# Stick-breaking attention with queries on partitions and a reversed scan, in an eight-core hybrid decoder step

## The chip, the cores and the metric

The kernel is one program on all 8 NeuronCores of a Trainium2 chip, each with its own data. A core has TensorE (matmuls, written PE, with its weight loads PEld), VectorE (DVE), ScalarE (ACT), GpSimd (POOL), and the DMA queue of SyncE (SP). The metric is the device time of the slowest core, in microseconds, as the median over runs.

## What is computed

One decoder layer: adaLN conditioning, stick-breaking attention and gated linear attention (GLA) side by side, an output projection, a squared-ReLU MLP and a final norm. A prompt of 1,024 tokens is cut over the cores (128 queries each); each core also has one sample sequence with 8 new tokens and 1,024 cached ones. The change lies in the stick-breaking part:

```
z = einsum("bqhd,bkhd->bhqk", q, k) * (SB_HEAD_DIM ** -0.5) + bias
log_stay  = where(k_pos < q_pos, log_sigmoid(-z), 0)          # = -softplus(z)
log_after = cumsum(log_stay, axis=keys, reverse=True) - log_stay
w = where(k_pos < q_pos, exp(log_sigmoid(z) + log_after), 0)  # = exp(z - sum of softplus from this key on)
o = einsum("bhqk,bkhd->bqhd", w, v)
```

There are 8 heads of 64, all in fp32.

## The kernel before

The order of work is written out by hand. One list, `SCRIPT`, made of `early_script`, `attention_script` and `late_script`, is walked by every engine, and each engine acts on the steps that concern it, with semaphores between them. The early part loads weights, splits each fp32 weight panel into two fp32r parts (`w_hi` by ScalarE, `w_lo` by GpSimd or VectorE), and makes K, Q, V and the GLA inputs as "jobs" of 24 matmuls. The last 18 jobs (panels VG0, VG1) are spread over the attention: two in each of steps 0 to 3, one in each of steps 4 to 13. Behind a job stand the matmuls of the GLA state (`state`). From step 14 on no job is left; the GLA output (`gla_out`, line 913) lies behind the score of step 14.

The attention has 18 units (`NU`): 16 of the prompt, one for the sample's new tokens, one for its cached ones. A prompt unit is one block of 128 keys for 4 of the 8 heads. Keys are on partitions, the queries of the 4 heads along the free axis (512 columns). The key blocks run from the last to the first, since the sums go backwards. Z is three accumulator banks taken in turn. In step s:

- `score(s)` on TensorE (lines 687 to 713): a matmul that lays the bias (698), four matmuls of 128 columns (702); for the sample's cache 32 matmuls with 16 columns each (725).
- softplus on ScalarE in three passes (984 Abs, 986 Exp, 988 Ln), finished on VectorE (1177), which splits it into two fp32r parts (`pa_sh`, `pa_sl`; 1183, 1185).
- `weigh(s-2)`: TensorE subtracts the sums within the block with a triangular matrix (752) and adds the block's total to a bank CARRY (764, 765); ScalarE copies CARRY out (1094), VectorE adds it (1379), ScalarE takes the exponential (1099, or 1104 where there is no carry). The sample's 8 blocks are summed by more matmuls (756, 758).
- `values(s-3)`: four matmuls of the weights with V (777); for the sample's cache 32 of 16 columns (741).

TensorE does a step in the order job, state, values(s-3), score(s), sums of weigh(s-2). ScalarE does softplus(s), then the exponential of s-2. Cores mask key blocks that come after their queries with `valid`. Early on, the step `constants` (1206 to 1225) makes the bias rows on VectorE. When the cached pages have been used, their slots take panels of the output projection (`used`, 427). Behind the attention the output projection O0 begins (line 942), its GLA half first.

Of the kernel before, what the change touches and what calls it, by code (L numbers as in the profile page):

```python
# [24 lines left out]
P = 128  # L25
D = 1024
KD = D // P
TP = 1024
# [27 lines left out]
V_B, V_GMIX, V_GFFN, V_GFIN, V_GOUT = 0, 48, 56, 64, 72  # L56
NVEC = 73
# [66 lines left out]
NU = 2 * NBLK + 2  # L124
U_NEW, U_PAST = NBLK, NBLK + 1
# [7 lines left out]
def is_prompt(u):  # L133
    return u not in (U_NEW, U_PAST)


def of(u):

    return (0, NBLK - 1 - u) if u < U_NEW else (1, NBLK + U_PAST - u)


def has_carry(u):
    return is_prompt(u) and of(u)[1] < NBLK - 1


def valued(u):

    return u + 1 - (u >= U_NEW)


def sums_carry(u):

    return is_prompt(u) and of(u)[1] > 0


def carries(u):

    return sum(sums_carry(v) for v in range(u + 1))


def carry_copies(u):

    return sum(has_carry(v) for v in range(u + 1))


def extent(u):

    return (NEW, HEADS * NEW) if u == U_NEW else (P, 512)

# [6 lines left out]
def early_script():  # L176
# [4 lines left out]
    steps.append(("turn", 0))  # L181
# [4 lines left out]
    for j in range(JOBS_OF["VG0"][0]):  # L186
# [7 lines left out]
        if j % 12 == 11 and j // 12 + 1 < NADA // 4:  # L194
            steps.append(("turn", j // 12 + 1))
            if j // 12 + 1 == NADA // 4 - 1:
                steps.append(("mul2", 0))
# [18 lines left out]
def attention_script():  # L216

    steps, v = [("begin", 0)], 0
    for s in range(NU + 3):
        if 1 <= s <= NU:  # L220
            steps.append(("softplus", s - 1))
        if 2 <= s < NU + 2 and has_carry(s - 2):
            steps.append(("carry", s - 2))
# [6 lines left out]
        for at_step, name in ((1, "VG1"), (U_PAST + 2, "O0"), (U_PAST + 5, "O1")):  # L230
            if s == at_step:
                steps.append(("split", name))
        if s == NU - 1 - NEARLY:
# [9 lines left out]
        if s == NU + 1 - NEARLY:  # L243
            steps.append(("gla_scale", 1))
        if s == NU + 3 - NEARLY:
            steps.append(("gla_norm", 0))
        if s == max(NU, NU + 3 - NEARLY):
# [20 lines left out]
def build(nc):  # L268
# [85 lines left out]
    a_, w = att("pa_a", [P, 2, 512]), att("pa_w", [P, 2, 512])  # L354
    sh, sl = att("pa_sh", [P, 2, 512], F32R), att("pa_sl", [P, 2, 512], F32R)
    cs, vgr = att("pa_carry", [P, 512]), att("vg_ring", [P, 2, 256])
# [4 lines left out]
    on = at("gl_on", [P, GH, GV], F32, a_att + 18432)  # L361
# [1155 lines left out]
```

## Time and profile before

| | us |
|---|---|
| median of 3 runs | 597.75 |
| lowest, highest | 597.6, 601.65 |
| the profiled execution | 596.72 |
| span of its slowest core (7) | 595.0 |
| spans of the 8 cores | 583.8 to 595.0 |

| engine | busy us of the span | share |
|---|---|---|
| PE | 520.2 | 87% |
| PEld | 458.0 | 77% |
| DVE | 258.7 | 43% |
| ACT | 229.8 | 39% |
| POOL | 159.1 | 27% |

All profile rows are from one execution, on core 7 if nothing else is said, with times from the start of its span. A row of the timeline has start, duration, engine, line, operation, what it writes and reads, shapes (partitions x elements), the count, and in brackets how long the engine was idle before and what ended that. "PEclk" is TensorE's granted clock as a share of 2.4 GHz. An fp32 matmul shows as two instructions, so four of them are written x8. Durations of matmuls overlap, so the time from one start to the next start tells what a group costs.

### The profile page before, as it was taken

To read this page: it belongs to the slowest core of one execution; us is meant where nothing else is said; L and a number is where in the kernel's file an instruction comes from. 1 tells how busy PE (TensorE), PEld (TensorE's weight loads), DVE (VectorE), ACT (ScalarE), POOL (GpSimd) and SP (SyncE) were. 2 spreads that over 40 slices of the span, in tenths; PEclk is the share of its full clock that TensorE was granted. 3 is DMA by queue.
4 is the path that set the end of the run, shared out by engine and by line. 5 is a ranking of instruction groups with operands and counts; after the bars stand their busy time and mean duration, and the time that the engine had idled before them with its cause. 6 is when DMAs were issued, how large, how long until landed. Compare 5 with 4: busy or idle time off the path is not lost.

```text
span 595.0 us, 8529 instructions; the slowest of 8 cores (583.8 to 595.0 us)
## 1 busy us (share of the span) xinstructions
PE 520.2 (87%) x3678; PEld 458.0 (77%) x3678; DVE 258.7 (43%) x379; ACT 229.8 (39%) x354; POOL 159.1 (27%) x88
## 2 busy tenths in 40 slices
PE   0566979997999999779998999988796999989995
PEld 0205768886798999778988898966596999989994
DVE  1207793000011324611234212043575899989715
ACT  2106661201115412223344314157554665675503
POOL 3303263133200222452040003020062433357400
PEclk9856989999899999797998969579896999999998
DMA  8999318648322030061031010264063777768601
GB/s 234 336 318 311 93 68 299 262 156 278 142 72 72 1 141 1 1 209 41 1 89 55 1 70 1 72 171 183 1 206 134 256 257 267 234 232 273 251 2 39
DMA packets 15657, 86.69 MB, mean 146 GB/s; under 512 B 2153, under 2 KB 6650, under 8 KB 7938
## 3 DMA queue, kind: packets, MB, share of 16 engines
q1 hardware_dynamic: 13456, 81.73, 40.7%
q0 software_dynamic: 1280, 4.20, 2.4%
q8 instruction: 29, 0.48, 0.3%
q10 hardware_dynamic: 882, 0.21, 0.2%
q14 instruction: 10, 0.08, 0.0%
HBM read 84.75 MB, written 1.38 MB: 145 GB/s over the span
## 4 chain that ended last, share of the span: by engine, by line
PE 63%; DVE 16%; DMA 10%; issue 5%; ACT 4%; another core or an unknown queue 1%; SPq 0%; POOL 0%; DVEq 0%; ACTq 0%; POOLq 0%
PE psum L658 12%; DMA ada_whole_g<-ada 10%; PE psum L652 8%; PE psum L654 8%; PE psum L653 8%; PE psum L659 4%; DVE relu_squared L1433 3%; PE psum L702 3%; PE psum L828 3%; PE psum L777 2%; PE psum L752 2%; PE psum L741 2%; PE psum L725 2%; DVE hidden L1198 1%; PE psum L698 1%
## 5 line engine op out<-in xcount | busy, mean ns | idle before, releaser
L465 POOL TENSOR_TENSOR w_lo<-w_raw,w_hi 128x2048 fp32r<-128x2048 f32 (+1 forms) x26 | 123.6, 4757 | 320.7 <-ACT w_hi L1036 320.6
L652 PE MATMUL psum<-w_hi,hT 128*128 128x256 f32 (+3 forms) x360 | 108.4, 301 | 0.5 <-issue 0.4
L654 PE MATMUL psum<-w_hi,hT 128*128 128x256 f32 (+3 forms) x360 | 105.1, 292 | 1.0 <-issue 1.0
L653 PE MATMUL psum<-w_lo,hT 128*128 128x256 f32 (+3 forms) x360 | 105.2, 292 | 0.0
L1036 ACT CAST w_hi<-w_raw 128x2048 fp32r<-128x2048 f32 (+1 forms) x48 | 91.1, 1908 | 15.7 <-DMA w_raw<-wdown 13.7
L652 PEld LDWEIGHTS psum<-w_hi,hT 128*128 128x128 f32 (+1 forms) x360 | 67.6, 188 | 9.1 <-issue 7.0
L653 PEld LDWEIGHTS psum<-w_lo,hT 128*128 128x128 f32 (+1 forms) x360 | 67.7, 188 | 2.9 <-issue 1.0
L658 PE MATMUL psum<-h2T,w_hi 128*128 128x272 f32 x256 | 64.0, 346 | 5.8 <-POOL h2T L636 3.0
L654 PEld LDWEIGHTS psum<-w_hi,hT 128*128 128x128 f32 (+1 forms) x360 | 67.3, 187 | 1.9 <-issue 0.5
L465 DVE TENSOR_TENSOR w_lo<-w_raw,w_hi 128x2048 fp32r<-128x2048 f32 x22 | 63.6, 2910 | 6.1 <-ACT w_hi L1036 6.0
L658 PE MATMUL psum<-hidden,w_hi 128*128 128x272 f32 x256 | 60.9, 336 | 2.7 <-DVE relu_squared L1422 2.7
L659 PE MATMUL psum<-h2T,w_lo 128*128 128x136 f32 x256 | 59.1, 231 | 0.0
L659 PE MATMUL psum<-hidden,w_lo 128*128 128x136 f32 x256 | 58.0, 227 | 0.0
L658 PEld LDWEIGHTS psum<-h2T,w_hi 128*128 128x128 f32 x256 | 50.0, 195 | 6.7 <-issue 5.8
L659 PEld LDWEIGHTS psum<-h2T,w_lo 128*128 128x128 f32 x256 | 50.8, 198 | 0.0
L658 PEld LDWEIGHTS psum<-hidden,w_hi 128*128 128x128 f32 x256 | 48.2, 188 | 2.8 <-DVE relu_squared L1422 2.8
L659 PEld LDWEIGHTS psum<-hidden,w_lo 128*128 128x128 f32 x256 | 49.0, 191 | 0.0
L652 PE MATMUL psum<-hT,w_hi 128*128 128x344 f32 x96 | 33.7, 351 | 7.5 <-DVE kT L508 3.9
L984 ACT ACTIVATE pa_a<-psum 128x512 f32<-128x512 f32 (+1 forms) x18 | 10.4, 576 | 76.8 <-PE psum L702 54.8
L653 PE MATMUL psum<-hT,w_hi 128*128 128x344 f32 x96 | 32.1, 334 | 0.0
L654 PE MATMUL psum<-hT,w_lo 128*128 128x344 f32 x96 | 32.0, 333 | 0.0
L652 PEld LDWEIGHTS psum<-hT,w_hi 128*128 128x128 f32 x96 | 19.1, 199 | 13.0 <-issue 6.3
(283 smaller groups left out, 853.4 us busy)
## 6 DMA issues: line engine op xcount, KB each, us to landing
ada_whole_g<-ada SPq DMA_DIRECT2D x9, 2048.0 KB, 8.7
w_raw<-wup SPq DMA_DIRECT2D x16, 1024.0 KB, 5.6
w_raw<-wdown SPq DMA_DIRECT2D x16, 1024.0 KB, 5.4
w_raw<-win SPq DMA_DIRECT2D x11, 1024.0 KB, 8.1
xT_raw<-xT SPq DMA_DIRECT2D x3, 1376.0 KB, 40.8
w_whole<-ada SPq DMA_DIRECT2D x2, 2048.0 KB, 22.7
w_raw<-wout SPq DMA_DIRECT2D x4, 1024.0 KB, 4.8
ada_whole_k<-ada SPq DMA_DIRECT2D x1, 2048.0 KB, 31.3
```

Source lines behind the costliest of these rows:

```text
L465: eng.tensor_tensor(lo[s][:, 0:size_of(n)], raw[s][:, 0:size_of(n)], hi[s][:, 0:size_of(n)], ALU.subtract).then_inc(s_loP if lo_on_pool(n) ...
L652: pe.matmul(out, w_hi, x_hi, start=(k == 0), stop=False)
L653: pe.matmul(out, w_hi, x_lo, start=False, stop=False)
L654: return pe.matmul(out, w_lo, x_hi, start=False, stop=last)
L658: pe.matmul(out[:, 0:2 * NO], w_hi, x, start=start, stop=False, skip_group_check=True)
L659: return pe.matmul(out[:, 0:NO], w_lo, x[:, 0, :], start=False, stop=stop, skip_group_check=True)
L702: last = pe.matmul(z[:, p * P:(p + 1) * P], kT[HALF[g], p, j * P:(j + 1) * P], qT[HALF[g], p, 0:P], start=False, stop=True, skip_group_che ...
L725: last = pe.matmul(z[:, c:c + 16], pages[:, j, p, :], qbd[:, p, :], start=False, stop=True, skip_group_check=True)
L741: last = pe.matmul(z[:, p * 16:(p + 1) * 16], pages[:, j, p, :], w[:, U_PAST % 2, c:c + 16], start=False, stop=(j == NBLK - 1), skip_group ...
L828: last = pe.matmul(bank[2 + i // 4 % 2][q:q + 8, :], cpad[:, k, i % 4, :], wk[:, k, :], start=(i % 4 == 0 and k < 4), stop=(i % 4 == 3 and ...
L1036: act.copy(hi[SLOT[i]][:, 0:size_of(i)], raw[SLOT[i]][:, 0:size_of(i)]).then_inc(s_hi, 1)
L1433: dve.scalar_tensor_tensor(out=tmp[:, q % 2], in0=tmp[:, q % 2], scalar=0.0, in1=tmp[:, q % 2], op0=ALU.max, op1=ALU.mult).then_inc(s_t2, 1)
```

## The change

A unit is now one head with half of the keys (512). The 128 queries are on the partitions and the keys along the free axis. The units of the prompt run in groups of four: the two heads of a pair with the late half of the keys, then the same with the early half. Unit 8 (`U_LATE`) and unit 9 (`U_EARLY`) are the sample, with its heads and new tokens on partitions, 32 for each pair of heads.

- The score is one matmul of 512 columns; the bias enters through the operand `bias_of` of the ScalarE and VectorE passes; the causal mask is one matmul of 128 columns in the late halves. The sample's scores are four matmuls of 512 columns for each half, each to its own 32 partitions.
- The sums of softplus are one scan of VectorE along the reversed free axis. The late half's last value is kept in `edge` and begins the early half. The triangular matmuls, CARRY and its copy, and the fp32r split go.
- Weights have queries on partitions, but the value matmul needs keys there. So TensorE transposes them in four pieces (`turn`) into the single bank TB, and ScalarE and VectorE take turns in copying them to `wT`. Values run for two units at once, in every other step.
- The sample's new tokens get a few small operations (`new`, `new_turn`) in steps 8 and 9, its output one transpose (`out_turn`) in step 13; all go through TB.
- V panels are multiplied with `valid` as they are copied out of the accumulator.
- The bias rows and other constants are no longer made.

```
-    for s in range(NU + 3):
-        if 1 <= s <= NU:
-            steps.append(("softplus", s - 1))
-        if 2 <= s < NU + 2 and has_carry(s - 2):
-            steps.append(("carry", s - 2))
+    for s in range(NU + 4):
...
+        if s in (U_LATE, U_LATE + 1):
+            steps.append((("new", "new_turn")[s - U_LATE], 0))
+        if s == U_EARLY + 4:
+            steps.append(("out_turn", 0))
+        if 0 <= s - 2 < NU:
+            steps.append(("turn", s - 2))
...
-        if s >= 3:
-            steps.append(("values", s - 3))
+        if s >= 3 and s % 2 == 0:
+            steps.append(("values", s - 4))
         if s < NU:
             steps.append(("score", s))
-        if 0 <= s - 2 < NU:
-            steps.append(("weigh", s - 2))
-        if s == NU - NEARLY:
+        if 0 <= s - 1 < NU:
+            steps.append(("weigh", s - 1))
+        if s < NU:
+            steps.append(("sum", s))
...
+TURNS = [("turn", u) for u in range(U_LATE - 2)] + [("new", 0)] + [("turn", U_LATE - 2), ("new_turn", 0)]
+TURNS += [("turn", u) for u in range(U_LATE - 1, U_EARLY + 2)] + [("out_turn", 0)] + [("turn", u) for u in range(U_EARLY + 2, NU)]
+def taken_by_act(i):
+    return TURNS[i][0] == "turn" and i % 2 == 0
...
+        if n in ("V0", "V1") and i < NBLK:
+            ok = valid[:, i:i + 1]
+            if evacuated_by_act(j):
+                eng.activation(dest, src, ACT.Copy, scale=ok).then_inc(s_evA, 1)
+            else:
+                eng.tensor_scalar(dest, src, ok, None, ALU.mult).then_inc(s_evD, 1)
...
+                n = turn_in_z(u) - 3
+                if n == SV:
+                    pe.wait_ge(s_so2, 1)
+                elif n >= 0:
+                    pe.wait_ge(s_xx, n + 1 - (n > SV))
...
+                    last = pe.matmul(z, qT[HALF[h], p, 0:P], kT[HALF[h], p, b * 512:(b + 1) * 512], start=True, stop=(b == 0),
+                                     skip_group_check=True)
+                    if b == 1:
+                        last = pe.matmul(z[:, 512 - P:512], ident16, causal16, start=False, stop=True, skip_group_check=True)
...
+                    for q in range(NPAIR):
+                        last = pe.matmul(z[q * QUAD:(q + 1) * QUAD, :], qbd[:, q, :], pages[:, j:j + 4, q, :], start=True, stop=True,
...
-                    pe.matmul(CARRY, negones, both[0], start=first, stop=False, skip_group_check=True)
-                    pe.matmul(CARRY, negones, both[1], start=False, stop=True, skip_group_check=True).then_inc(s_cy, 1)
...
+            def turn(kind, u):
+                i = TURNS.index((kind, u))
+                if i > 0:
+                    turn_copied(pe, i - 1)
+                if kind == "turn":
+                    pe.wait_ge(s_w, u + 1)
+                    for c in range(4):
+                        last = pe.transpose(TB[:, c * P:(c + 1) * P], a_[:, u % 2, c * P:(c + 1) * P], ident)
...
+                        for h in range(2):
+                            c = (2 * p + h) * HD
+                            last = pe.matmul(O[HALF[h], p * P:(p + 1) * P], V[:, 4 * b + j, c:c + HD], wT[:, (u + h) % 3, j * P:(j + 1) * P],
+                                             start=(u == 0 and j == 0), stop=(b == 0 and j == 3), skip_group_check=True)
...
-                elif step == "carry":
-                    act.wait_ge(s_cy, carries(i - 1))
-                    at_least(act, s_xx, carry_copies(i - 1))
-                    act.copy(cs, CARRY).then_inc(s_cc, 1)
...
+                    act.wait_ge(s_xx, i + 1)
+                    act.activation(a_[:, i % 2], a_[:, i % 2], ACT.Exp).then_inc(s_w, 1)
...
+            def relu(u):
+                dve.wait_ge(s_pa, 3 * u + 1)
+                dve.tensor_scalar(r_[:, u % 2], Z[turn_in_z(u) % 3], bias_of(u), 0.0, ALU.add, ALU.max).then_inc(s_re, 1)
+            def backwards(t):
+                return t[:, ::-1]
+            def scan(u):
+                sums = r_[:, u % 2]
+                i = 2 if not is_prompt(u) else of(u)[2]
                 dve.wait_ge(s_pa, 3 * u + 3)
-                dve.scalar_tensor_tensor(out=av, in0=z, scalar=0.0, in1=av, op0=ALU.max, op1=ALU.add).then_inc(s_sp, 1)
-                dve.wait_ge(s_sp, u + 1)
-                at_least(dve, s_y, u if u == U_PAST + 1 else u - 1)
-                at_least(dve, s_cy, carries(u - 2))
-                if is_prompt(u):
-                    ok = valid[:, of(u)[1]:of(u)[1] + 1]
-                    dve.tensor_scalar(hv, av, ok, None, ALU.mult).then_inc(s_sh, 1)
-                    dve.wait_ge(s_sh, u + 1)
-                    dve.scalar_tensor_tensor(out=lv, in0=av, scalar=ok, in1=hv.bitcast(F32), op0=ALU.mult, op1=ALU.subtract).then_inc(s_sl, 1)
+                dve.wait_ge(s_re, u + 1)
+                if is_late_half(u):
+                    before = 0.0
+                    if u == U_LATE:
+                        dve.wait_ge(s_nd, 3)
+                        before = rn_s[:, 0:1]
                 else:
-                    dve.tensor_copy(hv, av).then_inc(s_sh, 1)
-                    dve.wait_ge(s_sh, u + 1)
-                    dve.tensor_tensor(lv, av, hv, ALU.subtract).then_inc(s_sl, 1)
+                    dve.wait_ge(s_ed, sum(is_late_half(v) for v in range(u)))
+                    before = edge[:, i:i + 1]
+                dve.tensor_tensor_scan(backwards(sums), backwards(a_[:, u % 2]), backwards(sums), before, ALU.add, ALU.add).then_inc(s_sc, 1)
+                dve.wait_ge(s_sc, u + 1)
+                if is_late_half(u):
+                    dve.tensor_copy(edge[:, i:i + 1], sums[:, 0:1]).then_inc(s_ed, 1)
+                dve.scalar_tensor_tensor(out=a_[:, u % 2], in0=Z[turn_in_z(u) % 3], scalar=bias_of(u), in1=sums, op0=ALU.add,
+                                         op1=ALU.subtract).then_inc(s_xx, 1)
...
-                    dve.wait_ge(s_bias, 16)
-                    dve.tensor_copy(bhi, bsb).then_inc(s_br, 1)
-                    dve.wait_ge(s_br, 1)
-                    dve.tensor_tensor(bsb, bsb, bhi.bitcast(F32), ALU.subtract).then_inc(s_br, 1)
-                    dve.wait_ge(s_br, 2)
-                    for r in range(0, P, 32):
-                        g = r // 64
-                        src = (bhi.bitcast(F32) if r % 64 == 0 else bsb)[r:r + 1]
-                        heads = src.rearrange("o (a h) -> o a h", h=2)[:, :, g:g + 1].to_broadcast([1, NPAIR, P])
-                        dve.tensor_copy(by_pair(bias[r:r + 1]), heads).then_inc(s_br, 1)
-                        if g == 0:
-                            dve.tensor_copy(bias_s[r:r + 1].rearrange("o (h q) -> o h q", h=HEADS),
-                                            src.rearrange("o (h q) -> o h q", q=1).to_broadcast([1, HEADS, NEW])).then_inc(s_br, 1)
```

The first place is TensorE in step 4, from the value matmuls to the first matmul of the next job. Before (`pa_w` are the weights, `bias_rows` the bias, `pa_sh` and `pa_sl` the two parts of softplus):

```order
L777 MATMUL psum<-pa_w,v 64x128 [waits weights_made]
L777 MATMUL psum<-pa_w,v 64x128 x3
L698 MATMUL psum<-bias_rows,ones_r 128x512 [waits weights_made]
L702 MATMUL psum<-qT,kT 128x128 x4
L752 MATMUL psum<-pa_sh,negtri 128x512 [waits softplus_lo]
L752 MATMUL psum<-pa_sl,negtri 128x512
L764 MATMUL psum<-pa_sh,negones 128x512 [waits carry_copied]
L765 MATMUL psum<-pa_sl,negones 128x512
```

After (`pa_a` are the weights of the unit before, with queries on partitions; the last row is the next job's first matmul):

```order
L758 MATMUL psum<-pa_wT,v 64x128 [waits turned_copied_by_dve,turned_copied_by_act]
L758 MATMUL psum<-pa_wT,v 64x128 x7
L714 MATMUL psum<-kT,qT 128x512 [waits exponent_made]
L717 MATMUL psum<-causal_143,ident_142 128x128
L736 MATMUL psum<-ident,pa_a 128x128 [waits weights_made,turned_copied_by_act]
L736 MATMUL psum<-ident,pa_a 128x128 x3
L670 MATMUL psum<-w_hi_53,hT 128x256 [waits job_out_by_dve,panel_lo_by_pool]
```

Behind the score now stand the transposes of the unit before it, which wait for its weights, and the next job stands behind them.

The second place is ScalarE in the same part of the program, from the softplus of a unit to that of the next. Before:

```order
L984 ACTIVATE pa_a<-psum 128x512 [waits softplus_lo,scored]
L986 ACTIVATE pa_a<-pa_a 128x512 [waits softplus_act]
L988 ACTIVATE pa_a<-pa_a 128x512 [waits softplus_act]
L1099 ACTIVATE pa_w<-pa_w,invalid_bias 128x512 [waits carry_added]
L1094 COPY pa_carry<-psum 128x512 [waits carry_added,carry_summed]
```

After (the last row is the copy of transposed weights out of TB):

```order
L980 ACTIVATE pa_a<-psum,bsb 128x512 [waits turned,scored]
L982 ACTIVATE pa_a<-pa_a 128x512 [waits softplus_act]
L984 ACTIVATE pa_a<-pa_a 128x512 [waits softplus_act]
L1097 ACTIVATE pa_a<-pa_a 128x512 [waits exponent_made]
L537 COPY pa_wT<-psum 128x512 [waits turned]
```

The exponential keeps its place behind the softplus of a later unit; that unit is now the next one, and before it was the one after the next.

## Rows read from the trace of the kernel before

**Rows 1.** Chain that ended last: start us, us, engine, tile, line, count.
```profile
268.82 0.53 PE psum L698
...
305.20 0.89 PE psum L702 x8
...
311.50 0.89 PE psum L702 x8
...
340.36 10.34 PE psum L725 x64
...
364.40 1.86 PE psum L756 x14
...
371.32 10.57 PE psum L741 x64
...
430.01 1.09 PE psum L777 x8
```

**Rows 2.** Stretches: busy of PE, PEld, DVE, ACT, POOL; PEclk; DMA share; GB/s.
```profile
300.00:340.00 40.00, 38.44 (x279) 33.62 (x278) 15.56 (x27) 17.65 (x33) 7.58 (x8) 0.96 0.19 54
372.00:400.00 28.00, 26.10 (x135) 22.26 (x135) 5.52 (x10) 7.80 (x12) 2.38 (x1) 0.67 0.37 111
```

**Rows 3.** Waits, 264 to 445 us: total us, times, longest us.
```profile
PE psum L777 <- ACT pa_w L1099: 7.5, 5, 1.8
```

**Rows 4.** Timeline of TensorE: from a job's first matmul to the next one's.
```profile
276.99 0.38 PE L652 MATMUL psum<-w_hi,hT 128*128 128x256 f32 x1
...
280.39 0.50 PE L698 MATMUL psum<-bias_rows,ones_r 64*128 64x512 f32 x1
...
281.72 0.39 PE L652 MATMUL psum<-w_hi,hT 128*128 128x256 f32 x1
```

**Rows 5.** Chain again: pieces whose form the change uses, and the GLA output.
```profile
161.03 1.83 PE psum L828 x16
...
401.73 1.14 PE psum L921 x8
...
405.69 1.17 PE psum L930 x16
...
422.31 0.64 PE psum L936 x4
```

**Rows 6.** Timeline of all engines: from a score's end to the next value matmuls.
```profile
409.13 0.50 PE L752 MATMUL psum<-pa_sh,negtri 128*128 128x512 f32 x1
...
409.23 0.60 ACT L984 ACTIVATE pa_a<-psum 128x512 f32<-128x512 f32 x1 [2.02 <-PE psum L702]
...
409.90 0.69 DVE L1379 TENSOR_TENSOR pa_w<-psum,pa_carry 128x512 f32<-128x512 f32 x1 [6.18 <-PE psum L752]
409.93 0.39 PE L765 MATMUL psum<-pa_sl,negones 128*128 128x512 f32 x1
...
411.06 0.71 ACT L1099 ACTIVATE pa_w<-pa_w,invalid_bias 128x512 f32<-128x512 f32 x1
...
411.82 0.87 PE L777 MATMUL psum<-pa_w,v 128*64 128x128 f32 x6 [1.51 <-ACT pa_w L1099]
```

**Rows 7.** Groups of VectorE: the scan that is there (busy us, mean ns, idle before).
```profile
L1321 DVE TENSOR_TENSOR_SCAN gl_bc<-log_decayT 128x128 f32<-128x128 f32 x2 | 0.8, 402 | 0.0
```

**Rows 8.** Stretches of 2 us after two waits (columns as in rows 2).
```profile
396.00:398.00 2.00, 2.00 (x9) 1.57 (x8) 0.69 (x1) 1.54 (x1) 0.38 (x1) 0.50 1.04 270
420.00:422.00 2.00, 2.00 (x6) 1.39 (x6) 0.51 (x1) 1.60 (x3) 0.00 (x0) 0.50 0.00 0
```

**Rows 9.** A stretch of core 0 (columns as in rows 2).
```profile
410.00:420.00 10.00, 7.78 (x27) 5.49 (x26) 4.01 (x10) 3.50 (x4) 0.00 (x0) 0.50 0.00 0
```

**Rows 10.** Timeline: two casts for bias rows, and TensorE behind them.
```profile
82.97 4.56 DVE L1224 CAST bias_rows_new<-bsb 1x64 fp32r<-1x64 f32 x1
87.56 4.74 DVE L1222 CAST bias_rows<-bsb_hi 1x512 fp32r<-1x512 f32 x1
...
93.45 0.36 PE L658 MATMUL psum<-hT,w_hi 128*128 128x272 f32 x1 [1.10 <-DVE kT L508]
```

More of the change, by code:

```diff
@@ L133, in is_prompt, with is_late_half, turn_in_z, takes @@
 def is_prompt(u):
-    return u not in (U_NEW, U_PAST)
+    return u not in (U_LATE, U_EARLY)
 def of(u):
[L139 to L168, printed above, removed]
+    i = u if u < U_LATE else u - 2
+    return i // 4, 1 - i // 2 % 2, i % 2
+def is_late_half(u):
+    return u == U_LATE or (is_prompt(u) and of(u)[1] == 1)
+def turn_in_z(u):
+    return u if u <= U_EARLY else u + 1
+TURNS = [("turn", u) for u in range(U_LATE - 2)] + [("new", 0)] + [("turn", U_LATE - 2), ("new_turn", 0)]
+TURNS += [("turn", u) for u in range(U_LATE - 1, U_EARLY + 2)] + [("out_turn", 0)] + [("turn", u) for u in range(U_EARLY + 2, NU)]
+def taken_by_act(i):
+    return TURNS[i][0] == "turn" and i % 2 == 0
+def takes(i):
+    return sum(taken_by_act(k) == taken_by_act(i) for k in range(i + 1))
 SPLIT_AT = [("K0", 3, "QG"), ("K0", 4, "K1"), ("K1", 0, "RG0"), ("K1", 3, "G"), ("G", 1, "Q0"), ("G", 5, "V0"), ("V0", 2, "Q1"),
@@ L767, in values @@
-            def values(u):
-                if u == U_PAST:
-                    for j in range(NBLK):
-                        values_past(j)
-                if not is_prompt(u):
-                    return
-                pe.wait_ge(s_w, u + 1)
-                g, j = of(u)
-                for p in range(NPAIR):
-                    h = 2 * p + g
-                    last = pe.matmul(O[HALF[g], p * P:(p + 1) * P], V[:, j, h * HD:(h + 1) * HD], w[:, u % 2, p * P:(p + 1) * P],
-                                     start=(j == NBLK - 1 and p == 0), stop=(j == 0), skip_group_check=True)
+            def turn(kind, u):
[6 more added lines that the diff above has]
+                        last = pe.transpose(TB[:, c * P:(c + 1) * P], a_[:, u % 2, c * P:(c + 1) * P], ident)
+                elif kind == "new":
+                    pe.wait_ge(s_qb, 2)
+                    for q in range(NPAIR):
+                        last = pe.matmul(TB[q * QUAD:(q + 1) * QUAD, 0:NEW], qbd[:, q, :], kT[:, q, TP:T], start=True, stop=True,
+                                         skip_group_check=True)
+                elif kind == "new_turn":
+                    pe.wait_ge(s_na, 4)
+                    last = pe.transpose(TB[0:NEW, 0:P], an, ident)
+                else:
+                    pe.wait_ge(s_so2, 1)
+                    last = pe.transpose(TB[:, 0:P], out_rows, ident)
+                last.then_inc(s_tt, 1)
```

287 lines of the change are left out of this document (136 added, 151 removed).

## The prediction

> **What bounds the kernel now.** I read the page first, then the chain of work that ended last, then the busy time by stretches, and the timeline where the attention runs. The change touches the attention stage, from the first score at 268.8 us to the last value matmuls at 431.1 us [rows 1]: 162.3 us of 595. In the chain nearly every piece there is TensorE work: score matmuls (four of 128 columns, written "x8"), two matmuls for the sums, value matmuls. A step with one projection panel job takes 6.3 us (score at 305.20, next at 311.50). The sample's cached keys and values stand out: 10.3 and 10.6 us of matmuls with only 16 columns each, and 1.9 us of sums between them. From 300 to 340 us TensorE is busy for 38.4 of 40 us [rows 2]: it is the bound there. From 372 to 400 us its mean granted clock is 0.67, so half-speed work (1.2 instead of 2.4 GHz) is the second cost. It waits little: 7.5 us in the whole stage for ScalarE's exponential, all in the last steps, where no jobs are left to cover it [rows 3].
>
> **TensorE work taken away.** A job with its state matmuls is 3.4 us (276.99 to 280.39) and bias plus score 1.33 us (280.39 to 281.72) [rows 4]; 16 jobs (54.4 us) lie inside the stage in both kernels, and the gated attention's output (401.73 to 406.86, with its transposes 5.8 us, [rows 5]) too. Before, the rest is 16 scores x 1.33 = 21.3; the sums matmuls, 1.1 us for four (409.13 to 410.2, [rows 6]) in 14 units and 0.55 in two = 16.5; values 16 x 1.09 = 17.4; the sample 10.3 + 0.5 (bias) + 1.9 + 1.3 (the other sums) + 1.0 + 10.6 + 0.7 (its new tokens) = 26.3. Together 81.5.
>
> After: a score is one matmul of 512 columns of the same type, 0.9 us by the four of 128 that took 0.89 [rows 1], and 0.2 for a mask of 128 columns on every other pair of units: 16.0. Four transposes per unit, 0.64 us by the four of the gated output [rows 5]: 18 x 0.65 = 11.7. Values for a pair of units alternate between the two column halves, as the 8 matmuls of line 930 did in 1.17 us [rows 5]: 8 x 1.17 = 9.4. The sample's scores are four matmuls of 512 columns, each in its own 32-column strip. The matmuls of line 828 have that form: 8 of 512 columns in 1.83 us [rows 5], where 4,096 columns one after another would be 8 x 0.9 = 7.2. So 0.92 us for each half, 1.8 for both. Its values are 32 matmuls of 128 columns in the same four strips: between 1.8 us (again 4,096 columns) and 7 us (one after another); I take 3, near the row of the same form. Its new tokens are some 1.1 us. Together 43.0, so 38.5 us of TensorE work go. The largest parts are the sample (26.3 to 5.9) and the sums (16.5 to nothing).
>
> The Trainium skill, "TensorE: Matmul & The Clock Gate", section "LDWEIGHTS (loading the stationary operand)", says that a weight load costs by its columns and not by its rows. By that rule the sample's loads fall from 128 columns to 32, and the value term would stay near its lower end, 1.8 instead of my 3. No row of before has a load of 32 columns.
>
> **Waits put in.** This is the term that decides. In the order of the changed kernel TensorE computes the score of unit s and then at once the transposes of unit s-1; only after these come the job, the state and the values. The transposes wait for the exponential of s-1. ScalarE has that exponential behind the three softplus passes of unit s, and these wait for the score that TensorE has just ended. So each step has a closed loop: score, three passes, exponential, transposes. The same four ScalarE passes stand in the trace: the score ended as line 752 began at 409.13, Abs began at 409.23, the exponential at 411.06, and TensorE went on at 411.82 [rows 6]: 2.7 us. Before, other sums matmuls (1.1 us) or a job (3.4 us) lay behind a score, which is why [rows 3] holds only 7.5 us. Now the job is queued behind the waiting transposes and covers nothing. 14 steps (2 to 15) have this loop: 14 x 2.7 = 37.8. Step 16 is covered by the gated output's 5.1 us.
>
> Three steps wait longer: the sample's new tokens (two) and its output (one) pass through the one transpose bank, and VectorE frees it only after it has finished its scan and subtraction for the unit just scored. VectorE needs one 128-element scan of 0.40 us [rows 7] four times over, at most 1.6, and two passes over 512 elements at 0.69 [rows 6] behind the third softplus pass at 2.0 us: some 4.5 instead of 2.7, so 3 x 1.8 = 5.4. The next score after the sample's values waits 0.6 for a copy. At the end nothing covers the chain softplus, scan 1.6, subtraction 0.7, exponential 0.7, copy 0.6: with the last loop 6.3. Waits together 50.1, against 7.5 before. VectorE itself has 1.6 + 3 x 0.7 = 3.7 us of work in a step of 8, so it is hidden in the others.
>
> At equal speed the stage after is the work 54.4 + 5.8 + 43.0 = 103.2 plus 50.1 = 153.3 us. The stage before is 54.4 + 5.8 + 81.5 = 141.7 plus 7.5 = 149.2, and the remaining 13.1 us of its 162.3 are half-speed work.
>
> **Clock.** The sparse groups of 16 columns are gone, and so is the low clock around them. But waits also bring the clock down: after a wait of 1.5 us at 395.3, TensorE ran at 1.2 GHz for some 6 us, after 1.7 us at 417.4 for some 4 (a row from each stretch in [rows 8]), and after three other waits of 1.1 to 1.8 us it did not. That is 10 us at half speed from five waits, 1 us lost for each. Core 0 stayed at 0.50 throughout 410 to 420 [rows 9] with waits of that size. The new waits are 1.5 to 2 times as long, and 15 of them: I take 2 us each, 30 us, with 0.5 (clock nearly held) and 3 (most of the stage at half speed) as bounds, so 7 to 45.
>
> The same page, section "Part 4: PE-mode transpose", says that transposes do not count as TensorE activity for the clock as matmuls do. By that rule each of these waits would look 0.65 us longer to the clock. No row here has transposes apart from other matmuls, so it stands as a rival.
>
> **Constants.** Early in the kernel VectorE makes bias rows; two of these small casts took 4.56 and 4.74 us while GpSimd worked, and the key copy behind them was late for TensorE by 1.1 us [rows 10]. They are removed: -1.1 us. Value panels are now masked as they leave the accumulator, one pass in place of one pass: nothing. The transfers keep their order; the key-page slot is freed at the same step, and the output projection's first panel is needed more than 10 us later: nothing.
>
> **The sum.** Stage 153.3 + 30 = 183.3, against 162.3: +21.0; constants -1.1: +19.9. The profiled execution took 596.7 us, 1.0 below the median of the three runs. 596.7 + 19.9 + 1.0 = 617.6. **I predict 617 us.**
>
> **Rivals.**
> - *The loops cost clock and work as above:* 617, its own range 604 (1 us per wait) to 633 (3 us). Chance 0.66.
> - *The clock holds.* The work gone (38.5 us) is real, the jobs between the waits are dense, and the waits alone do not lower it. Then the stage is 153.3 and the kernel 153.3 - 162.3 - 1.1 = -10.1: 587.6, faster. It decides below 0.7 us lost per wait, since 15 x 0.7 takes back the 10. For it: three of five waits left the clock alone. Against it: these waits were shorter. Between it and the first lie the cases around no change. Chance 0.20 for all with up to 0.9 us per wait.
> - *Transposes do not hold the clock up,* so most of the stage is at half speed: 3 us per wait or more, 633 to 640. Chance 0.09. This is the skill's rule above, taken as a mechanism of this kernel.
> - *The strips do not run side by side:* the sample's scores +5.4, values +4: 627. [rows 5] speak against it: 0.03.
> - *VectorE becomes the bound:* a reversed scan four times as slow as the forward one (6.4 us) would add about 2 us per step, 645. Nothing in the trace shows a reversed scan; 0.02.
>
> **How the numbers follow.** A measurement of this kernel can tell about 1% from no change, that is 591.8 to 603.7. Faster by more takes less than 0.3 us of clock per wait: half of the second case, 0.09. Within 1%: the rest of that case and the low edge of the first, 0.15. Slower: 0.76. The range leaves out the fully held clock below and the slowest cases above: 597 to 636.
>
> **What the changed profile would show.** TensorE's transposes idle before them by 2.5 to 2.8 us, some 14 times, released by ScalarE's exponential; no such wait before step 2 or at the gated output. TensorE busy time in the stage lower in spite of half-speed stretches; the sample's scores near 1 us per half. Granted clock in the stage of about 0.75 to 0.8, with short stretches of 0.50 after waits. The scan between 1.1 and 1.6 us. If the transposes hardly wait, or wait and the clock stays at 1.00, the prediction is wrong; if the waits are there and the stage is under 165 us, only the clock term is.

## The result and the profile after

| | before | after |
|---|---|---|
| median, us (runs) | 599.7 (4) | 617.45 (4) |
| lowest, highest | 597.6, 619.33 | 614.99, 620.84 |
| the profiled execution | 596.72 | 616.31 |
| span of its slowest core | 595.0 (core 7) | 614.4 (core 3) |

The changed kernel is slower: its ratio to the kernel before is 1.033, with a 95% interval of 1.0208 to 1.0451. The predicted 617 us was met. The two profiled spans differ by 19.4 us. Medians here are over all runs, ratios over the runs outside a slower state in which one die shows a lower clock, and where a profile fell into that state a core of the other die is shown.

The page of the changed kernel, slowest core: busy time of the engines, the granted clock in 40 slices, and the shares of the chain that ended last.

```profile
PE 502.9 (82%) x3515; PEld 430.8 (70%) x3515; DVE 260.5 (42%) x381; ACT 231.4 (38%) x353; POOL 157.0 (26%) x82
...
PEclk9976978999999999899788778765588999979998
...
PE 61%; DVE 14%; DMA 11%; ACT 9%; issue 4%; SPq 1%; POOL 0%; DVEq 0%; POOLq 0%; ACTq 0%
```

TensorE is busy for 17 us less than before, and the kernel is still 19 us longer. The clock row sags from slice 20 to slice 29, within the attention (slices 18 to 30). ScalarE has 9% of the chain, where it had 4% before.

The attention stage as one stretch of each kernel, from the first score to the first matmul of O0 (columns as in [rows 2]); before:

```profile
268.80:431.10 162.30, 152.72 (x996) 131.59 (x994) 49.37 (x86) 64.48 (x126) 21.27 (x11) 0.86 0.19 61
```

After, and then four parts of it:

```profile
265.60:447.26 181.66, 134.07 (x831) 100.62 (x831) 63.80 (x98) 65.95 (x125) 23.25 (x13) 0.74 0.17 60
...
265.00:286.00 21.00, 18.01 (x130) 14.01 (x129) 6.85 (x11) 7.90 (x12) 5.87 (x3) 1.00 0.19 72
299.40:306.20 6.80, 5.34 (x25) 3.57 (x26) 2.36 (x3) 1.87 (x4) 0.00 (x0) 0.50 0.00 0
306.20:313.10 6.90, 4.19 (x36) 2.87 (x34) 2.75 (x5) 2.83 (x5) 4.71 (x4) 0.99 0.40 118
405.20:447.26 42.06, 33.38 (x155) 20.79 (x155) 18.18 (x29) 22.25 (x52) 4.75 (x2) 0.50 0.33 123
```

So the stage went from 162.3 to 181.7 us. TensorE sits idle for 181.7 - 134.1 = 47.6 us of it, where it was 162.3 - 152.7 = 9.6 us before, and its mean clock fell from 0.86 to 0.74. Up to 405 us the low clock comes in eleven stretches of 3 to 7 us, some 51 us together. Each begins during a wait of TensorE or within 1.5 us of its end, as the one at 299.4 does. From 405.2 us to the end of the stage it is a single stretch of 42 us.

The waits of TensorE after, 260 to 455 us, which answer to [rows 3]:

```profile
PE psum L736 <- ACT pa_a L1097: 33.6, 13, 2.7
PE psum L736 <- DVE new_sums L1368: 4.4, 1, 4.4
PE psum L736 <- DVE sample_out L537: 4.1, 1, 4.1
PE psum L744 <- ACT new_a L1092: 2.8, 1, 2.8
PE psum L736 <- DVE new_wT L537: 1.4, 1, 1.4
PE psum L758 <- ACT pa_wT L537: 0.8, 1, 0.8
```

Line 736 is the transposes and line 1097 the exponential. Of the 13 waits of the first row, twelve are 2.6 to 2.7 us long and one, at the end, is 1.2. One loop as the chain shows it (start, us, engine, tile, line), first at full speed in step 2 and then in a step where the clock had fallen:

```profile
284.58 1.07 PE psum L714 x2
285.67 0.70 ACT pa_a L980
286.39 0.64 ACT pa_a L982
287.07 0.51 issue
287.59 0.62 ACT pa_a L1097
288.34 0.63 PE psum L736 x4
...
298.18 0.70 ACT pa_a L980
298.90 0.64 ACT pa_a L982
299.56 0.63 ACT pa_a L984
300.19 0.53 ACT pa_a L1097
300.86 1.08 PE psum L736 x4
```

From the score's end at 285.65 to the transposes at 288.34 it is 2.7 us: Abs, Exp, Ln and the exponential of the unit before, which VectorE had made ready long ago. In the second step the four transposes take 1.08 us and not 0.63: they come behind a wait and run at 1.2 GHz.

### The profile page after: what moved, and what is told of

It reads as the page before. It is cut to its first block, busy times and chain, and to the rows that moved or that the text cites. A ratio compares the mean times of both kernels' runs of the same rounds, so it can differ in the third digit from the quotient of the medians.

```text
span 614.4 us, 8231 instructions; the slowest of 8 cores (600.2 to 614.4 us)
## 1 busy us (share of the span) xinstructions
PE 502.9 (82%) x3515; PEld 430.8 (70%) x3515; DVE 260.5 (42%) x381; ACT 231.4 (38%) x353; POOL 157.0 (26%) x82
## 4 chain that ended last, share of the span: by engine, by line
PE 61%; DVE 14%; DMA 11%; ACT 9%; issue 4%; SPq 1%; POOL 0%; DVEq 0%; POOLq 0%; ACTq 0%
PE psum L676 12%; DMA ada_whole_g<-ada 11%; PE psum L670 9%; PE psum L671 9%; PE psum L672 9%; PE psum L677 4%; PE psum L714 3%; DVE relu_squared L1435 3%; PE psum L825 3%; PE psum L736 3%; PE psum L758 2%; ACT pa_a L980 2%; ACT pa_a L982 2%; ACT pa_a L984 1%; DVE hidden L1199 1%
## 5 line engine op out<-in xcount | busy, mean ns | idle before, releaser
L670 PE MATMUL psum<-w_hi,hT 128*128 128x256 f32 (+3 forms) x360 | 114.4, 318 | 0.0
L671 PE MATMUL psum<-w_lo,hT 128*128 128x256 f32 (+3 forms) x360 | 110.2, 306 | 0.0
L672 PE MATMUL psum<-w_hi,hT 128*128 128x256 f32 (+3 forms) x360 | 109.7, 305 | 0.0
L1032 ACT CAST w_hi<-w_raw 128x2048 fp32r<-128x2048 f32 (+1 forms) x48 | 91.2, 1907 | 20.5 <-DMA w_raw<-wdown 16.4
L670 PEld LDWEIGHTS psum<-w_hi,hT 128*128 128x128 f32 (+1 forms) x360 | 72.0, 200 | 7.3 <-issue 5.3
L671 PEld LDWEIGHTS psum<-w_lo,hT 128*128 128x128 f32 (+1 forms) x360 | 72.0, 200 | 2.1
L672 PEld LDWEIGHTS psum<-w_hi,hT 128*128 128x128 f32 (+1 forms) x360 | 71.6, 199 | 1.9
L466 DVE TENSOR_TENSOR w_lo<-w_raw,w_hi 128x2048 fp32r<-128x2048 f32 x22 | 60.8, 2777 | 12.2 <-ACT w_hi L1032 12.2
L676 PE MATMUL psum<-hidden,w_hi 128*128 128x272 f32 x256 | 63.5, 345 | 2.7 <-DVE relu_squared L1424 2.7
L676 PEld LDWEIGHTS psum<-h2T,w_hi 128*128 128x128 f32 x256 | 50.1, 196 | 6.6 <-issue 5.6
L736 PE MATMUL psum<-ident,pa_a 128*128 128x128 f32 x72 | 17.4, 389 | 43.5 <-ACT pa_a L1097 33.6
L736 PEld LDWEIGHTS psum<-ident,pa_a 128*128 128x128 f32 x72 | 11.4, 196 | 51.1 <-issue 37.9
L670 PE MATMUL psum<-hT,w_hi 128*128 128x344 f32 x96 | 35.1, 365 | 7.2 <-DVE kT L516 4.0
L980 ACT ACTIVATE pa_a<-psum,bsb 128x512 f32<-128x512 f32 x16 | 11.0, 688 | 59.9 <-PE psum L714 33.7
L671 PE MATMUL psum<-hT,w_hi 128*128 128x344 f32 x96 | 33.4, 348 | 0.0
```

The lines of the kernel that those rows point to most:

```text
L466: eng.tensor_tensor(lo[s][:, 0:size_of(n)], raw[s][:, 0:size_of(n)], hi[s][:, 0:size_of(n)], ALU.subtract).then_inc(s_loP if lo_on_pool(n) ...
L670: pe.matmul(out, w_hi, x_hi, start=(k == 0), stop=False)
L671: pe.matmul(out, w_hi, x_lo, start=False, stop=False)
L672: return pe.matmul(out, w_lo, x_hi, start=False, stop=last)
L676: pe.matmul(out[:, 0:2 * NO], w_hi, x, start=start, stop=False, skip_group_check=True)
L736: last = pe.transpose(TB[:, c * P:(c + 1) * P], a_[:, u % 2, c * P:(c + 1) * P], ident)
```

## The experiments

All but the seventh are edits of the changed kernel (617.45 us). Each is compared with runs of the kernel before on its own chip, whose medians lay between 599.5 and 601.5 us. A ratio is always to the kernel before.

**1. The V matmuls ahead of the transposes in TensorE's order.** This undoes the place of the wait and nothing else: the job is in front of the waiting instruction again.

```
     for s in range(NU + 4):
+        for _ in range(2 if s < NEARLY else 1):
+            ...
         if s in (U_LATE, U_LATE + 1):
             steps.append((("new", "new_turn")[s - U_LATE], 0))
         if s == U_EARLY + 4:
             steps.append(("out_turn", 0))
         if 0 <= s - 2 < NU:
             steps.append(("turn", s - 2))
-        for _ in range(2 if s < NEARLY else 1):
-            ...
```

> The steps of the transposes (and those of the sample's new tokens) stand behind the job and its state instead of ahead of them; the same work otherwise. Theory (the new closed loop is what costs: 2.7 us of wait in each of 14 steps, and half-speed work after the waits): the 12 waits of steps 2 to 13 are covered by a job of 3.4 us, so TensorE's idle time before the transposes falls by some 32 us, and most of the half-speed work goes too: 560 to 575 us, faster than the kernel before. Rival (the work itself grew, or the clock falls for its own reasons): 605 us or more, since no work is removed.

Measured: 572.61 us, ratio 0.949 (0.9366 to 0.9612). The stage of its slowest core, and TensorE's wait for the exponential:

```profile
270.70:403.80 133.10, 113.18 (x833) 82.96 (x831) 65.18 (x97) 65.82 (x125) 21.65 (x12) 0.87 0.20 72
```

```profile
PE psum L736 <- ACT pa_a L1097: 12.7, 5, 3.2
```

With the same instructions in another order, the stage is 48.6 us shorter than in the changed kernel. Idle time is 19.9 us in place of 47.6. The busy time of the same 833 matmuls (831 recorded after) is 113.2 in place of 134.1: those 21 us are clock. Of the five waits that are left, three of 2.7 us and one of 1.3 are in steps that have no job. The fifth, of 3.2 us, is in a step with a job in which ScalarE's Abs began only at 314.96 us, 5 us after its score; the profile names nothing on this core that it waited for.

**2. The exponential ahead of the softplus on ScalarE.** TensorE's order is that of the change. The loop is opened at its other end: the transposes no longer wait for a ScalarE that is busy with the new scores.

```
-        if s < NU:
-            steps.append(("score", s))
         if 0 <= s - 1 < NU:
             steps.append(("weigh", s - 1))
         if s < NU:
+            steps.append(("score", s))
+        if s < NU:
             steps.append(("sum", s))
```

> Only the place of one step: ScalarE takes the exponential of unit s-1 ahead of the softplus of unit s. Theory: the transposes of s-1 find their weights ready when the score of s has ended, in the steps with jobs and in those without: the waits nearly vanish (under 10 us of 40 left), the granted clock of the stage rises from 0.74 to 0.9 or more, and the time is 550 to 570 us. Rival (the wait only moves, from the exponential to VectorE's scan and subtraction): TensorE then waits as long for the same transposes, and the time stays at 605 to 617 us.

Measured: 577.48 us, ratio 0.954 (0.9475 to 0.9607). That is 7.5 us above the upper end of what was expected. The stage, an early stretch and a late one, and the waits:

```profile
271.10:409.80 138.70, 119.12 (x833) 87.66 (x831) 66.43 (x97) 66.01 (x125) 23.20 (x12) 0.81 0.20 69
...
298.00:325.00 27.00, 22.19 (x173) 16.37 (x174) 16.20 (x24) 14.16 (x25) 9.32 (x8) 0.99 0.28 79
378.00:410.00 32.00, 27.89 (x132) 17.74 (x133) 17.21 (x27) 18.59 (x49) 4.24 (x2) 0.51 0.34 130
```

```profile
PE psum L736 <- DVE new_sums L1368: 4.3, 1, 4.3
PE psum L736 <- DVE sample_out L537: 4.1, 1, 4.1
...
PE psum L736 <- ACT pa_a L1097: 3.3, 2, 2.1
PE psum L744 <- ACT new_a L1092: 2.3, 1, 2.3
```

The wait for the exponential went from 33.6 us to 3.3, so it was the ScalarE queue and not the exponential's own data. What I had missed: the three long steps of the sample stay as they are, and the clock is at 0.51 in the late stretch although nearly all waits are gone there (27.9 of 32 us busy). The half speed sets in at 378.9 us, behind the wait of 2.1 us, and lasts to the end of the stage. So these waits are not needed to keep TensorE at half speed once it is there.

**3. More TensorE work behind the score.** Two matmuls of 512 columns whose result nobody reads go ahead of the transposes in steps 2 to 15. They take 1.9 us of each wait of 2.7.

```
     for s in range(NU + 4):
+        if 2 <= s < 16:
+            steps.append(("fill", s))
...
+                elif step == "fill":
+                    ...
+                    for _ in range(2):
+                        pe.matmul(b, ident, kT[:, 0, 0:512], start=True, stop=True, skip_group_check=True)
```

> Ahead of the transposes in steps 2 to 15, TensorE does two more matmuls of 512 columns (1.75 us at full speed, 3.5 at half) whose result nobody reads; the wait itself stays. Theory (about 25 us of the loss are half-speed work that the waits cause): the granted clock of the stage rises from 0.74 to above 0.9 and the time falls to 590 to 603 us, though TensorE has 25 to 30 us more work. Rival (the clock is not a matter of the waits): the clock stays near 0.75, the extra work at half speed overruns the wait by 0.8 us, and the time is 617 to 630 us.

Measured: 591.86 us, ratio 0.986 (0.9802 to 0.9914). The stage:

```profile
273.30:428.90 155.60, 133.41 (x889) 89.02 (x887) 64.88 (x97) 65.73 (x125) 22.28 (x12) 0.93 0.18 62
```

The loop is as long as it was, and TensorE has about 27 us more to do (14 times 1.9), yet the kernel is 26 us faster. Nothing but the clock can give that: it is 0.93 over the stage, against 0.74. Without the added matmuls the busy time is 133.4 - 27 = 106 us; the same instructions took 134 us in the changed kernel. So the clock cost the changed kernel about 28 us against this run. This run isn't at full speed either: 0.93 over 155.6 us is some 22 us at half speed, in which 8 to 10 us more are lost (an estimate: about half of the 19 us of busy time there). Against full speed the clock cost the changed kernel some 36 us, and its work is some 98 us.

**4. The same with transposes.** Eleven transposes of 128 columns stand where the two matmuls stood.

```
-                    for _ in range(2):
-                        pe.matmul(b, ident, kT[:, 0, 0:512], start=True, stop=True, skip_group_check=True)
+                    for c in range(11):
+                        pe.transpose(b[:, c % 4 * P:(c % 4 + 1) * P], kT[:, 0, 0:P], ident)
```

> The run with more matmuls in the loop (591.9 us) again, but what stands ahead of the transposes of steps 2 to 15 is eleven transposes of 128 columns in place of the two matmuls of 512 columns: by the row of four transposes, 0.63 us at full speed, that is 1.7 us of TensorE, as before, and their result is read by nobody. Theory (TensorE keeps its speed through any instruction that keeps it busy, transposes too): as with the matmuls, 588 to 600 us. Rival (transposes don't count for the granted clock): TensorE falls to half speed as in the changed kernel, the added work takes up to twice as long and comes on top of part of the waits: 617 to 640 us.

Measured: 595.03 us, ratio 0.994 (0.9894 to 0.9977). The stage and a part of it; then two groups of the timeline of TensorE that follow one another:

```profile
270.20:426.00 155.80, 125.16 (x987) 96.41 (x985) 65.22 (x98) 65.93 (x125) 22.37 (x12) 0.93 0.18 63
...
290.00:330.00 40.00, 32.87 (x257) 25.64 (x256) 15.18 (x21) 14.65 (x25) 8.51 (x8) 1.00 0.20 54
```

```profile
334.64 1.42 PE L917 MATMUL psum<-ident,kT 128*128 128x128 f32 x11
335.99 0.25 PE L742 MATMUL psum<-kT,q_new_by_head 128*32 128x8 f32 x8
```

The eleven took 1.35 us from start to start, somewhat less than intended. They held the clock just as the matmuls did: 1.00 from 290 to 330 us and 0.93 over the stage. The rival in which transposes don't hold the clock falls. The Trainium skill, "TensorE: Matmul & The Clock Gate", section "Part 4: PE-mode transpose", says that they don't count as activity for the clock as matmuls do; for this fp32 form the runs show otherwise, and the measurement decides.

**5. A longer loop through ScalarE.** Two copies of 512 columns more ahead of each exponential.

```
                 elif step == "weigh":
                     act.wait_ge(s_xx, i + 1)
+                    for n in range(2):
+                        ...
+                        act.copy(spare, a_[:, i % 2]).then_inc(s_more, 1)
                     act.activation(a_[:, i % 2], a_[:, i % 2], ACT.Exp).then_inc(s_w, 1)
```

> Two copies more of 512 columns on ScalarE ahead of each exponential (some 1.2 us per unit), into a tile that nobody reads. Theory (the loop score, softplus, exponential, transposes is closed in each step): 14 waits and the last steps grow by 1.2 us each, about 20 us, and the clock falls somewhat further: 635 to 650 us. Rival (the loop is not closed, another engine sets the pace): under 622 us.

Measured: 628.43 us, ratio 1.047 (1.041 to 1.0523), 11 us more than the changed kernel and 7 less than the lower end expected.

```profile
269.50:464.80 195.30, 132.36 (x832) 101.86 (x830) 64.38 (x97) 85.65 (x161) 22.07 (x11) 0.77 0.14 49
```

```profile
PE psum L737 <- ACT pa_a L1102: 48.8, 13, 3.9
```

The waits are 15 us longer in sum (48.8 against 33.6, line 737 being the transposes here), and idle time with them, 62.9 against 47.6 us. But the busy time is 132.4 against 134.1: waits of 3.9 us cost no more clock than those of 2.7. I had expected the clock to fall further, and it did not.

**6. A longer path through VectorE.** Two copies of 512 columns more between scan and subtraction, so that VectorE's part of a unit is 1.4 us longer.

```
                 dve.wait_ge(s_sc, u + 1)
+                for n in range(2):
+                    ...
+                    dve.tensor_copy(spare, Z[turn_in_z(u) % 3]).then_inc(s_more, 1)
```

> The changed kernel with two copies of 512 columns more on VectorE in every unit, between the reversed scan and the subtraction, of scores into a tile that nobody reads (result nobody needs). At the rows of 512-column copies and subtractions on VectorE (about 0.7 us each) that is 1.4 us more in each of 18 units. Theory (the loop closes over ScalarE and TensorE; VectorE's part of a unit runs behind the V matmuls and is on the path only at the sample steps and at the end): 4 to 6 of the 18 units feel it, so 6 to 8 us, some of it doubled where TensorE then falls to half speed: 621 to 628 us. Rival (VectorE is the bound of the loop): every unit feels it, 18 x 1.4 = 25 us, so 638 us or more.

Measured: 618.88 us, ratio 1.029 (1.0196 to 1.0393). That is 1.4 us above the changed kernel at 23 us more of VectorE in the stage (86.9 in place of 63.8), and less than either theory gave. The stage, and three of TensorE's waits, in its slowest core:

```profile
270.73:455.86 185.13, 129.33 (x833) 97.11 (x831) 86.89 (x133) 65.82 (x125) 22.33 (x12) 0.77 0.14 52
```

```profile
PE psum L737 <- ACT pa_a L1098: 37.6, 14, 5.9
PE psum L737 <- DVE new_sums L1373: 5.7, 1, 5.7
PE psum L737 <- DVE sample_out L538: 5.5, 1, 5.5
```

The two waits at the sample steps grew by the 1.3 and 1.4 us that the copies take (from 4.4 and 4.1), so that part of the path is as I had it. The wait for the exponential grew in one place alone, to 5.9 us: there ScalarE and VectorE both stood idle for some 3 us after the score, for something that the profile does not name and that is not the copies. Idle time in all is 55.8 us against 47.6, some 5 us of it from the copies; but the busy time is 129.3 against 134.1 at a clock of 0.77, which hides it. That the time hardly rose is therefore in part luck of the clock. VectorE does not bound this kernel: the loop's waits stay at 2.7 us.

**7. The kernel before, with the loop closed.** The layout is all that of before; only the job stands behind the value matmuls, so that nothing lies between the sums and the values of the next step.

```
-        for _ in range(2 if s < NEARLY else 1):
-            ...
         for at_step, name in ((1, "VG1"), (U_PAST + 2, "O0"), (U_PAST + 5, "O1")):
             ...
         if s >= 3:
             steps.append(("values", s - 3))
+        for _ in range(2 if s < NEARLY else 1):
+            ...
         if s < NU:
             steps.append(("score", s))
```

> The kernel before the change with one edit in its order of steps: the V matmuls of a step stand behind the value matmuls, so that the value matmuls come right after the sums that their exponential needs, as the transposes do in the changed kernel. All of the layout is that of before. Theory (the time is lost to a loop over TensorE, VectorE and ScalarE that closes without V matmuls in it, whatever the layout): sums to values is a subtraction and an exponential, about 1.6 us of wait in some 11 to 14 of the steps, and about as much again to the clock that falls: 617 to 632 us. Rival (it is the transposes and the layout that cost, not where the wait stands): 605 us or less.

Measured: 621.38 us, ratio 1.034 (1.019 to 1.0484). On core 5 of its profile, and then on core 5 of the kernel before, TensorE's wait of line 777 (values) for the exponential:

```profile
PE psum L777 <- ACT pa_w L1099: 18.3, 13, 1.7
```

```profile
PE psum L777 <- ACT pa_w L1099: 7.8, 6, 1.8
```

The stage of the same core, with the loop closed and then before:

```profile
264.38:438.41 174.03, 152.21 (x996) 128.97 (x994) 51.05 (x87) 64.45 (x126) 22.22 (x12) 0.89 0.19 65
```

```profile
261.05:421.92 160.87, 151.19 (x996) 129.40 (x994) 49.38 (x86) 64.37 (x126) 21.26 (x11) 0.88 0.18 60
```

So the order alone makes the kernel before as slow as the changed one. Its value matmuls wait 13 times for 1.4 us, as [rows 6] would have it (1.51 there). These waits, with the three others there are for line 1104, are 14 us more than before, and the stage is 13 us longer at the same busy time and the same clock. The half of the theory that put as much again to the clock failed: waits of 1.5 us cost next to none here, where those of 2.7 us in the changed kernel did cost clock. The span of core 5 is 16.4 us longer in all; 3.3 of them lie ahead of the stage, and why was not looked into.

**8. Both orders together.**

> The changed kernel with both orders of the two runs before: the V matmuls ahead of the transposes in TensorE's order, and the exponential of the unit before ahead of the softplus of this one on ScalarE. Theory (only the wait of the transposes and the clock that falls with it were lost; each edit takes one part): more than either alone (572.6 and 577.5 us) but far less than the sum of 44.8 and 40 us, because each alone leaves only about 16 us (first order) or 7 us (second) of that wait: 555 to 568 us. Rival (both take the same wait, and what is left is work and the steps at the samples): 569 to 577 us.

Measured: 567.21 us, ratio 0.946 (0.9363 to 0.9553), at the upper end of what was expected.

```profile
264.40:393.40 129.00, 115.71 (x833) 83.45 (x831) 66.19 (x97) 66.02 (x125) 21.65 (x12) 0.86 0.24 74
...
371.00:404.00 33.00, 29.25 (x161) 22.21 (x159) 14.18 (x30) 14.71 (x34) 5.84 (x2) 0.56 0.15 51
290.00:340.00 50.00, 44.70 (x357) 33.33 (x356) 26.18 (x41) 23.46 (x43) 7.72 (x8) 1.00 0.22 64
```

```profile
PE psum L736 <- ACT pa_a L1097: 3.3, 3, 1.8
```

Only 13.3 us of the 129 are idle now. The clock is no better than in the first run (0.86 and 0.87): it is 1.00 from 290 to 340 us, where each step has V matmuls, and 0.56 from 371 to 404 us, where none has. The half speed begins behind the wait of 1.8 us, at 362.5, and lasts to the end of the stage.

**9. The V matmuls spread further.** The eighth version with `NEARLY = 2` in place of 4, so jobs last to step 15.

> The version with both orders (567.2 us), with two V matmul jobs a step only in the first 2 steps in place of 4, so that jobs last until step 15 and the state, the output and the norm of the linear attention stand two steps later. In the trace of that version TensorE is at half speed from 371 to 404 us with 26 us of work in it, which is the steps without V matmuls. Theory (a V matmul job in a step keeps the clock up): a third of the half-speed stretch goes, 4 to 6 us faster: 560 to 564 us. Rival (the linear attention's norm and output come later and are waited for at the end of the stage): 567 to 575 us.

Measured: 564.83 us (5 runs, 564.0 to 567.0; the kernel before 599.6 beside it).

```profile
270.50:397.20 126.70, 113.97 (x833) 82.52 (x831) 65.94 (x97) 66.28 (x125) 21.37 (x11) 0.87 0.21 76
...
371.00:397.00 26.00, 22.39 (x124) 14.78 (x124) 13.56 (x23) 15.64 (x44) 0.00 (x0) 0.61 0.49 201
```

The stage is 2.3 us shorter and the time 2.4 us lower than in the eighth run, between the two expectations and with overlapping runs, so whether spreading helps stays open. By its median it is the fastest version measured, some 35 us below the kernel before.

## Why the prediction came out

Taken by its steps, in the order of the sum:

- **The waits (50.1 us) were right in place, number and length.** The loop is 2.7 us as read from [rows 6], in the eleven steps foretold that have nothing longer; the second run shows that it is the queue behind softplus that makes it, the seventh that it costs the kernel before as well. The three longer steps, put at 4.5 us each, were 4.4, 4.1 and 2.8 + 1.4. The end was sized too large: 6.3 us foretold, 4.7 there (2.7, 1.2 and 0.8), since the GLA's transposes and the values of the pair before, both at half speed, covered some of it. Idle time in all was 47.6 us.
- **The work.** 833 matmul records in place of 996, and at nearly full clock about 106 us (third and fourth run), which at full speed is some 98 (an estimate, third run) where 103.2 was foretold. Single terms were off in both directions. The score is 1.05 to 1.07 us and not 0.9. A pair's values are 0.87 to 1.03 in place of 1.17. The sample's scores were 1.04 per half (0.92), and its values 1.88 + 0.40 for the new tokens' part (3 foretold for the cached ones).
- **The scan** took 1.23 to 1.28 us for 512 elements, inside the bound of 1.6 and proportionally less than [rows 7].
- **The clock (30 us) is the term whose model failed, and its size was near by luck.** It cost some 36 us by the third run's estimate, 6 more than foretold, and the work was some 5 less than foretold: the two misses cancel in the sum. The mean of 0.74 is just under the 0.75 to 0.8 foretold. The failed step is the price per wait, "2 us each" for 15 waits alike. Up to 405 us it is about right: in the eleven stretches at half speed TensorE is busy for some 44 us and so loses some 20, in twelve steps with a long wait, of which only the first is not followed by such a stretch. From 405.2 us on it is not: three waits of 2.7 us and one of 1.2 stand in 42 us at 0.50, in which TensorE is busy for 33.4 us and loses some 16. The GLA output there takes 9.2 us (417.7 to 426.9), where it had 5.1 before. Nor does the price follow the length of the wait: waits of 3.9 us cost no more than those of 2.7 (fifth run), and those of 1.5 us next to nothing (seventh run), where [rows 8] had been read as 1 us for each.

  What the runs show in its place: a wait of 2.7 us nearly always brings half speed and one of 1.5 us seldom does; full speed is back within 3 to 7 us where V matmuls follow, and late or not at all where none do (second and eighth run, 31 us each at 0.50 up to the end of the stage, with few waits). With matmuls or transposes added in each wait up to step 15 the clock stays up in the first steps without V matmuls too (third and fourth run). What it is in those last steps that keeps the clock down, the gaps or the small matmuls, was not separated. That the rival "the clock holds" fell is shown by the same rows.
- **The constants (-1.1).** The wait of line 658 for the key copy in [rows 10] is gone. The other one there, for the first K job, is unchanged (3.9 us before, 4.0 after).
- **Nothing for the V copies and the transfers:** no wait of the stage has a transfer or a V copy behind it.

Stage 183.3 foretold and 181.7 measured. The outside of the stage is 432.7 us in both profiles (595.0 - 162.3 and 614.4 - 181.7), so the 1.1 us do not show in the total.

Two sums of the prediction were off without moving the forecast. In its stage before "at equal speed", 141.7, the sample's 10.3 and 10.6 us stand as the trace has them, though 13.7 of these 20.9 us ran at half speed:

```profile
344.10:350.70 6.60, 6.60 (x33) 6.60 (x33) 0.00 (x0) 0.00 (x0) 0.00 (x0) 0.50 0.00 0
374.80:381.90 7.10, 7.09 (x34) 6.98 (x33) 0.00 (x0) 0.00 (x0) 0.00 (x0) 0.50 0.01 2
```

At full speed the work gone is therefore some 7 us less than 38.5, and the half-speed cost of before as much more than 13.1. And 1 us per wait gives 617.6 - 15 = 602.6 as the low end of the first rival's range, not 604.

The other rivals: strips of 32 columns do run side by side (8 matmul records of 512 columns in 1.04 us), and VectorE is not the bound (sixth run). The sample's values took 1.88 us. The Trainium skill, "TensorE: Matmul & The Clock Gate", section "LDWEIGHTS (loading the stationary operand)", says that a weight load costs by its columns; the 1.8 us weighed by that rule came out nearer than my own 3. By form, the loads of 32 columns (line 771) and those of 128 (line 736) are:

```profile
L771 PEld LDWEIGHTS psum<-w_whole,pa_wT 128*32 128x32 f32 x64 | 1.7, 110 | 0.2 <-issue 0.2
```

```profile
L736 PEld LDWEIGHTS psum<-ident,pa_a 128*128 128x128 f32 x72 | 11.4, 196 | 51.1 <-issue 37.9
```

A quarter of the columns is a little over half of the time, so the load does fall with its columns, but not in proportion.

## What to carry to other kernels

When a change takes work away from the engine that bounds a kernel, look in its order for the first instruction that waits, and for what stood behind the last one that fed the wait: here 3.4 us of V matmuls moved behind the waiting transposes, and a layout that takes 37 us of TensorE time away (152.7 us of busy time before, 115.7 in the eighth run, both at a clock of 0.86) lost 20. Close each such loop on paper through every engine's queue; moving one block in the order, or letting the engine that answers do the old unit first, was worth 45 and 40 us with not one instruction changed. Where idle time cannot be filled with useful work, the clock of TensorE has to be counted too: here it fell in waits of 2.7 us, seldom in those of 1.5, and came back soon only where dense work followed.

## What the runs showed of the hardware that I had not expected

- Adding 27 us of matmuls that nobody needs made the kernel 26 us faster (third run), by clock alone.
- Waits of 2.7 and of 3.9 us lost the same clock: 134.1 and 132.4 us of busy time for the same matmuls (fifth run). Waits of 1.5 us, 13 of them, lost none that shows: 152.2 us of busy time against 151.2 (seventh run).
- Fp32 transposes hold TensorE's clock as matmuls do (fourth run, 1.00 from 290 to 330 us).
- ScalarE's Abs of 128x512 from the accumulator takes 0.69 us with a bias operand from memory (line 980), and took 0.60 without (line 984 before).
